# A trunk of two encoder layers on one core: P·V with V stationary in two column halves, the bias table signed on ScalarE, weights stored in 16 KB runs

## The edit

1. **P·V turned round.** V becomes the stationary operand (128 keys x 64 channels) and the transposed probabilities move (128 columns). Two heads `v = m-1, m`, one of each key/value half, are done together, one in the lower 64 output partitions (columns of the array) and one in the upper. The result has channels in partitions and queries in columns; so after each half tile ScalarE copies the bank to SBUF (`lift_a`, `lift_b`), TensorE transposes it back into the same bank (`back_a`, `back_b`), and `heads_a`, `heads_b` wait for that. Heads now lie in the order of the units; `g_grp`, the sinks and the rows of `w_out` are permuted to match before the launch. In a slot P·V now comes before the transposes, once for two units.
2. **The schedule** is moved to fit: `merged_0` goes from 20 to 16, `merged_1` from 22 to 23, the quarters of the output projection from 23 to 24 on, norm and router one or two slots later.
3. **The bias table** is made on the host with its closed columns; ScalarE turns its sign in tile 2's turn of the projection. GpSimd's instruction and its mask are gone.
4. **Weights** are stored so that a partition's 16 KB of a slot are one run. All six slots are handed out by TensorE as its first instructions; VectorE's staggered hand-out is gone.

```diff
-AFTER = [(8, "sink"), (8 + V_LAG, "heads_a"), (9 + V_LAG, "scale_a"), (15 + V_LAG, "heads_b"), (17 + V_LAG, "scale_b"),
-         (20, "merged_0"), (21, "split_0"), (22, "merged_1"), (23, "split_1")]
-AFTER += [(23 + 4 * half + quarter, f"out_{half}{quarter}") for half in range(2) for quarter in range(4)]
-AFTER += [(31, "norm"), (32, "normed"), (33, "normed_0"), (34, "normed_1"), (35, "router_0"), (36, "router_1")]
+AFTER = [(8, "sink"), (11, "lift_a"), (11, "back_a"), (12, "heads_a"), (13, "scale_a"), (16, "merged_0"), (17, "split_0"),
+         (19, "lift_b"), (19, "back_b"), (20, "heads_b"), (21, "scale_b"), (23, "merged_1"), (24, "split_1")]
+AFTER += [(24 + 4 * half + quarter, f"out_{half}{quarter}") for half in range(2) for quarter in range(4)]
+AFTER += [(32, "norm"), (33, "normed"), (34, "normed_0"), (36, "normed_1"), (37, "router_0"), (38, "router_1")]
...
 (SyncE, load)
-                sp.dma_start(ring[j][:, :, :], src[bass.ds(at, 1), :, :, 512 * n:512 * n + 512].rearrange("o p k f -> (o p) k f"))\
+                sp.dma_start(ring[j][:, :, :].rearrange("p k f -> p (k f)"), src[bass.ds(at, 1), n, :, :].rearrange("o p c -> (o p) c"))\
                     .then_inc(slot_loaded[j], 16)
 (GpSimd)
-                pool.wait_ge(bias_in, it * 16 + 16)
-                settle(pool)
-                bias = bias_c[:, :, :, :].rearrange("p h m c -> p (h m) c")
-                pool.tensor_tensor(bias, mask_c.unsqueeze(1).to_broadcast([P, 56, GRID]), bias, ALU.subtract)\
-                    .then_inc(bias_ready, 1)
 (ScalarE, projection, behind copies(i))
+                    if i == 2:
+                        act.wait_ge(bias_in, it * 16 + 16)
+                        settle(act)
+                        bias = bias_c[:, :, :, :].rearrange("p h m c -> p (h m c)")
+                        act.activation(bias, bias, ACT.Copy, scale=-1.0).then_inc(bias_ready, 1)
 (ScalarE and VectorE, copy of the transposed probabilities)
-                                act.wait_ge(pv_done, m - 1)
+                                act.wait_ge(pv_done, m // 2)
 (ScalarE, attention)
+                    if kind in ("lift_a", "lift_b"):
+                        half = "ab".index(kind[-1])
+                        act.wait_ge(pv_done, 8 * i + 4 * half + 4)
+                        if 2 * i + half:
+                            act.wait_ge(back, 2 * i + half)
+                        act.activation(lifted_o, bank[5 + half][:, :], ACT.Copy).then_inc(lifted, 1)
 (VectorE, start; heads_a and heads_b)
-            for j in range(2, RING):
-                dve.wait_ge(slot_loaded[j - 2], 16)
-                dve.sem_inc(slot_free[j], 1)
...
-                        dve.wait_ge(pv_done, 16 * i + 8 * half + 8)
+                        dve.wait_ge(back, 2 * i + half + 1)
 (TensorE, start)
+            for j in range(RING):
+                pe.sem_inc(slot_free[j], 1)
             pe.wait_ge(consts_in, 32)
-            for j in range(2):
-                pe.sem_inc(slot_free[j], 1)
 (TensorE, attention; in the slot, ahead of the transposes)
+                        m = k - V_LAG
+                        if 0 <= m < UNITS and m % 2 == 1:
+                            qp = unit(m % 16)[1]
+                            lo, nb = keys(m // 16, m % 16)
+                            pe.wait_ge(pt_by_s, m // 2 + 1)
+                            pe.wait_ge(pt_by_v, m // 2 + 1)
...
+                            for b in range(nb):
+                                for v in (m - 1, m):
+                                    g, vc = unit(v % 16)[2], unit(v % 16)[4]
+                                    ins = pe.matmul(bank[5 + qp // 4][g * HD:g * HD + HD, (qp % 4) * P:(qp % 4) * P + P],
+                                                    V[:, lo + b, vc:vc + HD], pbuf[:, 3 + v % 2, b * P:(b + 1) * P],
+                                                    start=(b == 0), stop=(b == nb - 1))
+                            ins.then_inc(pv_done, 1)
...
-                        m = k - V_LAG
-                        if 0 <= m < UNITS:
-                            _, _, _, _, vc, oc, _ = unit(m % 16)
-                            lo, nb = keys(m // 16, m % 16)
-                            pe.wait_ge(pt_by_v if m % 2 else pt_by_s, m // 2 + 1)
...
-                            for b in range(nb):
-                                ins = pe.matmul(bank[5 + oc // 512][:, oc % 512:oc % 512 + HD],
-                                                pbuf[:, 3 + m % 2, b * P:(b + 1) * P], V[:, lo + b, vc:vc + HD],
-                                                start=(b == 0), stop=(b == nb - 1))
-                            ins.then_inc(pv_done, 1)
+                    if kind in ("back_a", "back_b"):
+                        half = "ab".index(kind[-1])
+                        pe.wait_ge(lifted, 2 * i + half + 1)
+                        for a in range(4):
+                            ins = pe.transpose(bank[5 + half][:, a * P:(a + 1) * P], lifted_o[:, a * P:(a + 1) * P], ident)
+                        ins.then_inc(back, 1)
 (host)
+def tiled(a):
+    lead, n = a.shape[:-2], a.shape[-1] // 512
+    a = a.reshape(-1, KT, P, n, 512).transpose(0, 3, 2, 1, 4)
+    return a.reshape(lead + (n, P, KT * 512))
```

More of the change, by code:

```diff
@@ L89, in schedule @@
     return out
+SIDE_ITEMS = ("merged_0", "merged_1", "out_03", "out_13", "normed_0", "normed_1", "router_1")
+SIDE = {}
+for _kind, _i, _k in schedule():
+    if _kind in SIDE_ITEMS:
+        SIDE[_kind, _i] = len(SIDE) + 1
 def trunk(nc, x, c, w_ada, w_in, w_out, w_router, w_gate, w_up, w_down, g_final, consts, params, bias_rows, y):
@@ L217, in trunk @@
         sink_arg, sink_exp, heads_read, merged = part("sink_arg"), part("sink_exp"), part("heads_read"), part("merged")
+        lifted, back = part("lifted"), part("back")
         side_full, side_free = part("side_full"), part("side_free")
@@ L293, in _ @@
                 for n in range(ADA // 512):
[L294 removed]
+                    load(n % RING, layer * TURNS + n // RING, w_ada, layer, n)
                 with sp.Fori(0, SEQS) as s:
@@ L297, in _ @@
                     for n in range(MIX_CHUNKS):
-                        load(n, turn, in_v, layer, n)
+                        load(n, turn, w_in, layer, n)
                     sp.wait_ge(released, layer * EPOCHS + s + 1)
@@ L305, in _ @@
                     for n in range(2):
-                        load(4 + n, turn, out_v, layer, n)
+                        load(4 + n, turn, w_out, layer, n)
                 with sp.Fori(0, EXPERTS) as e:
@@ L559, in attend @@
                         half = int(kind[-1])
-                        act.wait_ge(side_full, 7 * i + 5 + half)
+                        act.wait_ge(side_full, SIDE[kind, i])
+                        if i and not half:
+                            act.wait_ge(side_full, SIDE["router_1", i - 1])
                         for k4 in range(4):
@@ L1302, in constants @@
     out[:, C_MASKA + 2 * P:C_MASKA + 3 * P] = np.where(k <= q, 0, BIG)
-    col = np.arange(P)[:, None] % GRID
-    start = np.clip(col - 8, 0, GRID - 16)
-    kc = np.arange(GRID)[None, :]
-    out[:, C_MASKC:C_MASKC + GRID] = np.where((kc >= start) & (kc < start + 16), 0, BIG)
     def table(pos, dim):
@@ L1322, in constants, with unit_rows @@
     return out
+def unit_rows():
+    return np.concatenate([np.arange(HD) + unit(u)[5] for u in range(16)])
 def columns(inputs):
@@ L1329, in columns @@
     for at, name in ((R_BIAS, "b_ada"), (R_GMIX, "g_mix"), (R_GFFN, "g_ffn"), (R_GGRP, "g_grp")):
-        a = np.asarray(inputs[name]).reshape(LAYERS, -1, P)
+        a = np.asarray(inputs[name])
+        if name == "g_grp":
+            a = a[:, unit_rows()]
+        a = a.reshape(LAYERS, -1, P)
         out[:, :, at:at + a.shape[1]] = np.moveaxis(a, 1, 2)
-    out[:, :, R_SINK:R_SINK + 8] = np.asarray(inputs["sink"])[:, None, :]
+    out[:, :, R_SINK:R_SINK + 8] = np.asarray(inputs["sink"])[:, None, [unit(u)[5] // HD for u in range(8)]]
     q, k = (np.asarray(inputs[name])[:, None, None, :] for name in ("q_gain", "k_gain"))
@@ L1345, in neighbour_rows @@
     row, at, inside = np.broadcast_arrays(m + 1 - r, np.clip(at, 0, COL_OFF - 1), (at >= 0) & (at < COL_OFF))
-    out = np.where(inside, np.asarray(rpb)[:, :, row, at], np.float32(0))
+    start = np.clip(c - NA_COLS // 2, 0, GRID - NA_COLS)
+    inside = inside & (kc >= start) & (kc < start + NA_COLS)
+    out = np.where(inside, np.asarray(rpb)[:, :, row, at], np.float32(-BIG))
     return np.ascontiguousarray(np.moveaxis(out, 1, 2)).reshape(LAYERS, P, 4 * 14 * GRID)
 _NAMES = ["w_ada", "w_in", "w_out", "w_router", "w_gate", "w_up", "w_down", "g_final"]
+_TILED = ("w_ada", "w_in", "w_out", "w_gate", "w_up", "w_down")
+def tiled(a):
+    lead, n = a.shape[:-2], a.shape[-1] // 512
+    a = a.reshape(-1, KT, P, n, 512).transpose(0, 3, 2, 1, 4)
+    return a.reshape(lead + (n, P, KT * 512))
 def kernel(**inputs):
@@ L1363 @@
     for name in _NAMES:
```

(5 more changed lines are left out.)

56 lines of the change are left out of this document (27 added, 29 removed).

## What the kernel has to compute

```python
mod = jnp.dot(jax.nn.silu(c), w_ada) + b_ada          # 6 x 1024 modulation values for a sequence
hn = rmsnorm(x, g_mix) * (1 + sc1) + sh1
x = x + gt1 * token_mixers(hn, ...)                    # attention, below
hn = rmsnorm(x, g_ffn) * (1 + sc2) + sh2
x = x + gt2 * expert_choice_ffn(hn, ...)               # 16 experts, 64 tokens of each sequence for each
```

## The kernel as it stood

| what | value |
|---|---|
| median of 3 runs (2948.8 to 2956.56) | 2949.22 us |
| the profiled execution's own time | 2948.64 us |
| its span in the trace | 2947.1 us |
| busy, share of the span: TensorE matmul, weight load | 88%, 56% |
| VectorE, ScalarE, GpSimd | 44%, 28%, 9% |
| mean granted TensorE clock | 0.923 of full speed |
| moved by DMA | 591.82 MB, mean 201 GB/s |
| largest line on TensorE, L1250 (experts) | 895.1 us |

### One profiled run, no edit

How to read it: one execution, slowest core, us unless ns; L and a number is a source line. 1 busy time by engine, 2 the same in 40 slices (tenths; PEclk the granted TensorE clock), 3 DMA queues, 4 the chain that set the end, 5 groups by cost and what they waited for, 6 DMA issues and landing times.

```text
span 2947.1 us, 32119 instructions
## 1 busy us (share of the span) xinstructions
PE 2602.3 (88%) x10690; PEld 1643.1 (56%) x10690; DVE 1306.8 (44%) x2604; ACT 813.3 (28%) x1613; POOL 258.5 (9%) x242
## 2 busy tenths in 40 slices
PE   4898978899499999999979899698985999999994
PEld 1456755567445555555536577465772555555552
DVE  0445535465433444333425554346544344433344
ACT  0215423153122222222212343224321222222221
POOL 0011000120000000000000110002000000000001
PEclk8798988999699999999979898798976999999997
DMA  9502112300479999999990301203006899999994
GB/s 349 205 13 103 44 45 82 114 23 23 157 261 334 339 335 353 334 332 333 340 372 1 115 22 43 105 1 115 33 33 228 314 340 335 353 333 334 332 341 167
DMA packets 271598, 591.82 MB, mean 201 GB/s; under 512 B 6350, under 2 KB 6350, under 8 KB 270928
## 3 DMA queue, kind: packets, MB, share of 16 engines
q1 hardware_dynamic: 251328, 514.87, 47.9%
q0 software_dynamic: 15536, 58.59, 6.6%
q10 hardware_dynamic: 4608, 16.78, 1.6%
HBM read 552.46 MB, written 39.85 MB: 201 GB/s over the span
## 4 chain that ended last, share of the span: by engine, by line
PE 75%; DVE 8%; issue 7%; DMA 3%; ACT 3%; SPq 2%; POOL 1%; POOLq 0%; PEld 0%; ACTq 0%; DVEq 0%; PEldq 0%
PE bank L1250 30%; PE bank L1103 5%; PE bank L1154 5%; PE bank L1268 4%; PE bank L1267 4%; PE bank L1269 4%; PE bank L1133 4%; PE bank L1180 2%; PE bank L1142 2%; DMA ring<-in_w_ada 2%; PE bank L1182 2%; PE bank L1181 2%; PE bank L1200 2%; SPq L289 2%; PE bank L1099 1%
## 5 line engine op out<-in xcount | busy, mean ns | idle before, releaser
L1250 PE MATMUL bank<-ring,hT 128*128 128x512 f32 x2048 | 895.1, 595 | 6.5 <-DVE hT L924 6.5
L1250 PEld LDWEIGHTS bank<-ring,hT 128*128 128x128 f32 x2048 | 388.3, 191 | 472.7 <-issue 470.0
L953 DVE TENSOR_TENSOR ring_r<-ring,down_hi 128x1024 fp32r<-128x1024 f32 x256 | 293.3, 1218 | 0.0
L947 DVE TENSOR_TENSOR pbuf<-pbuf,bank 128x512 f32<-128x512 f32 x64 | 44.0, 688 | 558.0 <-PE bank L1250 558.0
L598 ACT ACTIVATE down_hi<-ring 128x1024 fp32r<-128x1024 f32 x256 | 248.9, 1046 | 97.4 <-DMA ring<-in_w_down 97.4
L1154 PE MATMUL bank<-V,pbuf 128*128 128x64 f32 x1664 | 232.1, 280 | 39.6 <-ACT pbuf L545 29.4
L1154 PEld LDWEIGHTS bank<-V,pbuf 128*128 128x128 f32 x1664 | 216.5, 200 | 58.2 <-ACT pbuf L545 43.2
L1103 PE MATMUL bank<-ring,hT 128*128 128x512 f32 x512 | 229.9, 604 | 0.0
L1267 PE MATMUL bank<-down_hi,hid_hi 128*128 128x512 f32 x512 | 206.7, 404 | 0.0
L1268 PE MATMUL bank<-ring_r,hid_hi 128*128 128x512 f32 x512 | 202.9, 396 | 0.0
L1269 PE MATMUL bank<-down_hi,hid_lo 128*128 128x512 f32 x512 | 201.2, 393 | 0.0
(11 more groups left out here) (171 smaller groups left out, 3277.5 us busy)
## 6 DMA issues: line engine op xcount, KB each, us to landing
ring<-in_w_gate SPq DMA_DIRECT2D x64, 2048.0 KB, 10.8
ring<-in_w_up SPq DMA_DIRECT2D x64, 2048.0 KB, 10.4
ring<-in_w_down SPq DMA_DIRECT2D x64, 2048.0 KB, 14.5
ring<-in_w_ada SPq DMA_DIRECT2D x24, 2048.0 KB, 16.5
ring<-in_w_in SPq DMA_DIRECT2D x16, 2048.0 KB, 19.6
ring<-in_w_out SPq DMA_DIRECT2D x8, 2048.0 KB, 10.1
X<-residual ACTq DMA_DIRECT2D x24, 512.0 KB, 3.3
residual<-X POOLq DMA_DIRECT2D x16, 512.0 KB, 2.9
```

The source lines that it names most:

```text
L953: dve.tensor_tensor(ring_r[4 + n // 4][:, kk:kk + 2, :], ring[4 + n // 4][:, kk:kk + 2, :], full(down_hi[n // 4][kk // 4][:, kk % 4:kk % 4 ...
L1250: ins = pe.matmul(bank[2 * (n % 2) + half][:, :], hT[j % 2][:, k, :], ring[n][:, k, :], start=(k == 0), stop=(k == KT - 1))
```

## Forecast, written ahead of the run

TensorE was taken to bound the expert stage and mostly the attention loops, DMA the ada stages. 2948.64 - 27.0 (bias) - 16.5 (weights and start) - 20 (loops) = 2885 us, range 2848 to 2932.

## On the chip

The edit saved 2.4% of the run time.

The changed kernel takes **2878.28 us** (median of 4 runs, 2877.55 to 2879.84) against 2949.01 us (4 runs, 2945.54 to 2956.56): ratio 0.9758, interval 0.9738 to 0.9777, so about 71 us faster. Forecast were 2885 us and 2848 to 2932. The profiled execution took 2879.84 us, its span 2878.2 against 2947.1.

What follows compares the result with a forecast made beforehand.

Steps and rivals of the forecast that it cites:

- Bias: End of each projection: without VectorE's stall, turn_qk starts 6.75 us earlier, four times, -27.0 us.
- Weights and start: Both ada stages: ring at 434 instead of 387 GB/s (-7.0, -3.5) and earlier first loads (-6.0), -16.5 us.
- P·V: Attention loops: concurrent halves, a pair takes 1.05, 0.83, 0.61 us at four, three, two blocks; -13.7 us a loop.
- The waits: Attention loops: back waits for lift, 2.4 us in tile 0, some 4 at later borders, 2.7 in tile 1.
- The loops: Four attention loops: P·V's saving less the new waits, -5.0 us each, -20 us in all.
- tile 0: Loop's first tile: copy wait gone, A pairs and scores quicker, less back_a's wait and time; -2.5 us a loop.
- tile 2: Loop's third tile: slots 0 to 8 gain nothing net, slots 8 to 15 gain; -1.4 us.
- low clock in the longer wait: Attention loop: granted clock falls in the longer wait as it did at 307.29; +1 us a loop.
- Halves that don't overlap: Rival, P·V: halves run one after the other, a four-block pair costs 1.93 us; +92, 2977 us; chance 0.10.
- Waits that eat the loops: Rival, loops: five waits each followed by about 2 us of slow clock; +40, 2925 us; chance 0.25.
- The full saving of TensorE: Rival, loops: all TensorE saves and tile 0's waits show, -51 us; 2854 us; chance 0.24.
- Longer runs that bring no rate: Rival, weight loads: -6.0 instead of -16.5; 2895.5 us, inside the forecast's own range, chance 0.38 together.

Runs made afterwards that it cites:

- bias_gp: Changed kernel with the bias table's sign and mask back on GpSimd at the old place; 2914.7 us, ratio 0.9883 to the kernel before.
- after_again: The changed kernel itself, run once more as reference; 2880.41 us, ratio 0.9761 to the kernel before.
- pv_old: Changed kernel's bias, weights and start, with the product with V, schedule and head order of the kernel before; 2915.51 us, ratio 0.9879.
- lift_early: Changed kernel with lift one slot earlier and back, heads, scale and normed_0 one slot later; 2843.75 us, ratio 0.9642.
- experiment 4: Changed kernel with bias on GpSimd at its old place, plus 20 unread TensorE products ahead of each attend's last turn_qk; 2950.21 us, ratio 0.9995.
- experiment 1: Changed kernel with weights stored row by row again, so a slot's load has 2 KB runs; 2889.47 us, ratio 0.9792.
- start_old: Changed kernel with the old hand-out of ring slots: two after the constants, the others one by one by VectorE; 2884.13 us, ratio 0.9771.

## Review

### Why the prediction was right, point by point

**Bias: right, -27.7 for -27.0.** Place, size and what is late next came out as read from the earlier trace rows. Undone, it costs 34 to 36 us: 26.7 in bias_gp's four projection stages, and its loops are 7.8 longer than in the changed kernel's first profile, but only 4.1 longer than in after_again's. The prediction put only part of that aftermath into its sum, as half of the slow scores.

**Weights and start: right in the sum, -17.4 for -16.5, but partly by luck.** Loads start at 1.39 instead of 7.45 us, -6.1 for -6.0. From there to the last block it is 76.6 us instead of 81.4, -4.8 where the rate was to bring -7.0: 425 GB/s and not the 434, which came from a stretch of one microsecond, and other traffic in the same time. So the last block started at 77.98, where the terms gave 88.85 - 13.0 = 75.9, and `ada` ended near 82 us, not 75. What made up for it was in no term: behind that block to the first norm 5.7 us go by instead of 9.0, because it ran at full speed (1.92 us, in the earlier trace rows 3.64); in other profiles of the same program it did not. The Trainium skill, "DMA: Bandwidth & Descriptors", has some 358 GB/s as a core's limit (Specifications) and, for one core with its neighbour idle, 425 GB/s measured on a 16 MB transfer (Measured); the trace's 425 GB/s agrees with the second.

**P·V: right in mechanism and size of a pair**, 1.02 us for 1.05 at four blocks, 0.81 for 0.83 at three, 0.59 for 0.61 at two.

**The waits: right place, somewhat too dear.** In the first loop the changed kernel waits 2.17 us at tile 0's `back_a`, 1.86, 2.96 and 2.72 at the `back_b` of tiles 0 to 2 and 2.08 in the tail; forecast were 2.4, 2.7, and about 4. `back_a` of later tiles waits nowhere. Lifting earlier shows that these waits are what held the gain down.

**The loops: -22.9 for -20, but put together differently.** The first loop by eight slots, from the start of their first scores in the timeline to that of the next eight, us:

| kernel | tile 0, 0-7 | 8-15 | tile 1, 0-7 | 8-15 | tile 2, 0-7 | 8-15 | tile 3, 0-7 | sum |
|---|---|---|---|---|---|---|---|---|
| before | 15.0 | 16.9 | 17.4 | 24.3 | 23.3 | 24.3 | 23.3 | 144.5 |
| after | 9.6 | 17.3 | 17.5 | 23.4 | 23.7 | 23.4 | 20.6 | 135.4 |
| old P·V (pv_old) | 14.5 | 16.9 | 17.4 | 24.3 | 24.9 | 24.3 | 26.2 | 148.5 |
| old bias (bias_gp) | 13.0 | 17.8 | 17.6 | 23.4 | 22.0 | 23.4 | 24.1 | 141.2 |
| lift_early | 9.6 | 13.9 | 18.6 | 24.9 | 18.7 | 23.4 | 18.4 | 127.4 |

One loop is not enough, because the granted clock differs from loop to loop. The mean of the four loops, us in a loop:

| part | forecast | measured |
|---|---|---|
| tile 0 | -2.5 | -4.6 |
| tile 1 | -0.7 | -0.8 |
| tile 2 | -1.4 | +0.9 |
| tile 3 and the tail | -1.4 | -1.2 |
| low clock in the longer wait | +1 | within the tiles |
| sum | -5.0 | -5.7 |

Two terms were mis-sized, and their errors partly cancel. The places were right; that the sum came so near is partly luck. (For tile 1's -0.7 the prediction shows no working.)

- *Tile 0.* Its slots 0 to 7 took 15.0, 12.0, 15.4 and 16.4 us in the four loops before, at a granted clock of 0.64, 1.00, 0.67 and 0.58. Now they take 9.6, 9.6, 10.9 and 10.8 us, at 1.00, 1.00, 0.84 and 0.84. Where both have 1.00 the gain is 2.5 us. The rest goes with the low clock behind VectorE's stall, of which the sum counted 1.5 us. On the mean these slots gain 4.5 us; each edit alone brings 0.8 (pv_old) or 2.6 (bias_gp).
- *Tile 2.* Its slots 0 to 7 took 23.3 us in the first loop, which the prediction read, but 21.7 in the three others. Now they take 23.7, 24.5, 23.6 and 22.1 us, at a clock of 0.86, 0.81, 0.86 and 0.92 where those three had 1.00. So the wait and the clock behind it eat more than the whole gain of P·V there.

**What stays open.** The terms were added as if independent. At the medians bias and P·V bring about 20 us each while the other is old (start and weights, 17.4, taken off: 2953.07 - 2914.7 - 17.4 = 21.0 for P·V, 2953.07 - 2915.51 - 17.4 = 20.2 for the bias), but 34 to 36 us each when undone last. The granted clock of the loops goes with it: 0.82 to 0.85 with the old P·V alone, 0.83 to 0.87 in the kernel before, and in pv_old the loss lies in tile 2's slots 0 to 7. Why the clock falls there is not settled; the one attempt at the clock, experiment 4, was missized. The same program's second loop also took 245.7, 241.5 and 239.6 us in three profiles, so a term of 5 us in one loop cannot be read from one of them.

**The rivals.** Halves that don't overlap: set apart, a pair costs 0.46 us more, half of what was put, and the order written in the change avoids it. Waits that eat the loops: this rival was right in part. The five waits are there, 47.2 us over the four loops, and in the first loop the scores are slow right behind two of the first four: at 223.25 us 2.03 instead of 1.13, at 284.32 us 1.25 instead of 0.92. Behind the two others, at 241.64 and 330.61 us, they take 0.92 and 0.70, their full speed. Tile 2 lost by it, as above, but the loops lost nothing on balance, because tile 0 gained more. The full saving of TensorE: -51 was its figure; with the waits out the loops have -64 against before. Longer runs that bring no rate: out by experiment 1.

### What to carry to other kernels

A long instruction of one engine can cost by its place alone: look where the engine that it holds up is on the chain, and move it before replacing it. Where a step is split into producer and consumer on two engines, try the consumer a slot later than the producer; here that was worth 35 to 37 us, as much as the rewrite of the product itself. Terms that went with the granted clock did not add up here, so undo parts both from the old and from the new kernel, and compare all passes of a loop with their clocks, not one.

### What the runs showed that I had not expected

- The order of issue alone sets how far two column halves share TensorE: 16 products take 1.02 us when neighbours alternate, 1.48 when one half follows the other.
- A DMA of another queue lands late behind ring loads: 769 KB of constants took 4.8 us with two slots handed out after them (start_old), 7.9 with six loads of 2 KB runs ahead (runs_2k) and 12.6 with six of 16 KB runs. TensorE's first instruction moved from 9.68 to 17.39 us, and it cost nothing that shows, since the ring was the bound.
- GpSimd's 7.89 us instruction stops VectorE for as long in either place, 8.24 and 8.23 us against 0.56.
- A 128x512 f32 product of the constants runs as two instructions of 0.43 us each (17.40/40).
